# Transposing DMA transfers in place of TensorE transposes, in the mixer blocks of a bidirectional encoder layer

### What does this kernel compute?

```python
h = _rmsnorm(x, g_pre_mix)
q, k, v, g, u, sv, a_ret, a_sgu = jnp.split(h @ w_in, ...)
# retention, chunks of 128 positions, one scan in each direction
s = jnp.einsum('bhncd,bhnmd->bhncm', q, k) * dmat
intra = jnp.einsum('bhncm,bhnme->bhnce', s, v)
cross = jnp.einsum('bhncd,nbhde->bhnce', q * xi, r_prev)
o = _layernorm(fwd + flip(bwd)).reshape(B, S, 1024)
y_ret = (o * jax.nn.silu(g)) @ w_ret_o
y_sgu = (gelu(u) * spatial(_layernorm(gelu(sv)))) @ w_sgu_o
x = x + _rmsnorm((sigmoid(a_ret) * y_ret + sigmoid(a_sgu) * y_sgu) @ w_out, g_post_mix)
out = x + _rmsnorm(_conv_gated_mlp(_rmsnorm(x, g_pre_ffn), ...), g_post_ffn)
```

### Which lines change?

Keys are stored in HBM as rows of tokens, [4096, 512]. ScalarE issues one transposing transfer of 512 rows into kT for each block: the first ahead of the block's U evictions, the later ones at t = 16 of the block before. For each chunk ScalarE issues a transposing transfer of `on` (128x1024 bf16, SBUF to SBUF) into a new ring yT of two, at t = 4, 9, 14, 19, and VectorE reads yT in place of the PSUM bank. TensorE's transposes of keys and of `on`, ScalarE's evictions of the keys, and their places in the plan of PSUM banks go.

```diff
--- before.py
+++ after.py
@@ -79,7 +79,7 @@
     rb_scr = dscr("rb_scr", [NCHUNK, 128, D])
     x1_scr = dscr("x1_scr", [S, D], F32)
     v_scr = dscr("v_scr", [NST, 128, CPS * D])
-    k_scr = dscr("k_scr", [NST, 128, CPS * 512])
+    k_scr = dscr("k_scr", [S, 512])
     h_scr = dscr("h_scr", [NST, 128, 4096])
 
     def w_cols(k):
@@ -144,7 +144,7 @@
             rope = ring1("rope", 2, [128, T])
             kc = sb1("kc", [128, CPS, 512], BF16)
             kz = sb1("kz", [128, CPS, 512], BF16)
-            kT = sb1("kT", [128, CPS, 4, 128], BF16)
+            kT = sb1("kT", [128, 4, T], BF16)
             v8 = sb1("v8", [128, CPS, D], BF16)
             rbc = ring1("rbc", 2, [128, D], BF16)
             R32 = sb1("R32", [128, 4, 256])
@@ -156,6 +156,7 @@
             on = ring1("on", 2, [128, D], BF16)
             PT = ring1("PT", 2, [128, 512], BF16)
             xr = ring1("xr", 2, [128, D])
+            yT = ring1("yT", 2, [128, 8, 128], BF16)
             ss = ring1("ss", 4, [128, 2])
             st6 = ring1("st6", 2, [128, 4, 6])
             mv = ring1("mv", 2, [128, 4, 2])
@@ -188,11 +189,10 @@
 
             s_aset, s_vset, s_pset, s_z, s_g = sem("s_aset"), sem("s_vset"), sem("s_pset"), sem("s_z"), sem("s_g")
             p_ht, p_k, p_v, p_kv = sem("p_ht"), sem("p_k"), sem("p_v"), sem("p_kv")
-            p_sv, p_q, p_kt, p_wo, p_u, p_g = (sem("p_sv"), sem("p_q"), sem("p_kt"), sem("p_wo"), sem("p_u"), sem("p_g"))
-            p_ar, p_as, p_so, p_ro, p_s, p_o, p_yt, p_sp = (sem("p_ar"), sem("p_as"), sem("p_so"), sem("p_ro"),
-                                                            sem("p_s"), sem("p_o"), sem("p_yt"), sem("p_sp"))
-            a_sq, a_xn, a_v, a_rb, a_gs, a_kt, a_u = (sem("a_sq"), sem("a_xn"), sem("a_v"), sem("a_rb"), sem("a_gs"),
-                                                      sem("a_kt"), sem("a_u"))
+            p_sv, p_q, p_wo, p_u, p_g = (sem("p_sv"), sem("p_q"), sem("p_wo"), sem("p_u"), sem("p_g"))
+            p_ar, p_as, p_so, p_ro, p_s, p_o, p_sp = (sem("p_ar"), sem("p_as"), sem("p_so"), sem("p_ro"),
+                                                            sem("p_s"), sem("p_o"), sem("p_sp"))
+            a_sq, a_xn, a_v, a_rb, a_gs, a_u = (sem("a_sq"), sem("a_xn"), sem("a_v"), sem("a_rb"), sem("a_gs"), sem("a_u"))
             a_tg, a_tr, a_ts, a_on, a_wsq = sem("a_tg"), sem("a_tr"), sem("a_ts"), sem("a_on"), sem("a_wsq")
             v_hT, v_rm, v_R, v_st, v_ag, v_z, v_qm, v_qa = (sem("v_hT"), sem("v_rm"), sem("v_R"), sem("v_st"),
                                                             sem("v_ag"), sem("v_z"), sem("v_qm"), sem("v_qa"))
@@ -206,6 +206,7 @@
             d_wst = sem("d_wst")
             d_cast = sems("d_cast", len(BLK) - NW)
             d_kst, d_vst, d_rbst, d_hst = sem("d_kst"), sems("d_vst", 4), sems("d_rbst", 2), sems("d_hst", 2)
+            d_kt, d_yt = sem("d_kt"), sems("d_yt", 2)
             d_h, d_k, d_v, d_rp, d_rbc, d_xr = sem("d_h"), sem("d_k"), sem("d_v"), sem("d_rp"), sems("d_rbc", 2), sems("d_xr", 2)
 
             plan = {}
@@ -253,7 +254,6 @@
                     break
                 for h in range(4):
                     place(('Q', j, h), BIG, v_qm, 4 * j + h + 1)
-                    place(('KT', j, h), SMALL, a_kt, 4 * j + h + 1)
                     for b in (2 * h, 2 * h + 1):
                         place(('U', j, b), BIG, a_u, 8 * j + b + 1)
                 for t in range(-1, 24):
@@ -279,9 +279,6 @@
                     if t in SPAT_AT:
                         b = SPAT_AT.index(t)
                         place(('SP', j, b), SMALL, v_y, 8 * j + b + 1)
-                    if t in YT_AT:
-                        c = YT_AT.index(t)
-                        place(('YT', j, c), SMALL, v_yr, 4 * j + c + 1)
                 for b in range(8):
                     place(('SO', j, b), BIG, v_m1, 8 * j + b + 1)
                     place(('RO', j, b), BIG, v_m2, 8 * j + b + 1)
@@ -361,7 +358,7 @@
                         e.wait_ge(v_hT, 4 * u + 4)
                         e.dma_start(out=h_scr[s], in_=hTb[s % 2][:].rearrange("p k t -> p (k t)")).then_inc(d_hst[s % 2], 16)
                     e.wait_ge(g_rot, 2 * r + 2)
-                    e.dma_start(out=k_scr[s][:, c * 512:(c + 1) * 512], in_=kc[:, c, :]).then_inc(d_kst, 16)
+                    e.dma_start(out=k_scr[i * 128:(i + 1) * 128, :], in_=kc[:, c, :]).then_inc(d_kst, 16)
                     e.wait_ge(a_v, 2 * r + 2)
                     e.dma_start(out=v_scr[s][:, c * D:(c + 1) * D], in_=v8[:, c, :]).then_inc(d_vst[c], 16)
                     if r >= 2:
@@ -449,8 +446,8 @@
                         if j + 1 < NST:
                             load_rope(j + 1)
                             e.wait_ge(g_kz, NCHUNK + 4 * j + 4)
-                            e.wait_ge(p_kt, 4 * j + 4)
-                            e.dma_start(out=kc[:].rearrange("p c n -> p (c n)"), in_=k_scr[j + 1]).then_inc(d_k, 16)
+                            e.dma_start(out=kc[:], in_=k_scr[(j + 1) * T:(j + 2) * T, :].rearrange(
+                                "(c p) n -> p c n", p=128)).then_inc(d_k, 16)
                         load_w(j, 'RO0')
                         load_w(j, 'SO1')
                         if j + 1 < NST:
@@ -549,11 +546,6 @@
                     e.wait_ge(*wready(j, 'Q'))
                     for h in range(4):
                         featmm(p_q, ('Q', j, h), wslot(j, 'Q'), h, hT)
-                        if j > 0:
-                            e.wait_ge(d_k, 16 * j)
-                        else:
-                            e.wait_ge(g_rot, 2 * NCHUNK)
-                        trans(p_kt, ('KT', j, h), kc[:, h, :], 4)
                         for b in (2 * h, 2 * h + 1):
                             e.wait_ge(*wready(j, 'U%d' % (b // 4)))
                             featmm(p_u, ('U', j, b), wslot(j, 'U%d' % (b // 4)), b, hT)
@@ -571,10 +563,11 @@
                         i = 4 * j + c
                         if (t + 1) % 5 == 0 and c < CPS:
                             e.wait_ge(v_qa, 4 * j + 4)
-                            e.wait_ge(a_kt, i + 1)
+                            if c == 0:
+                                e.wait_ge(d_kt, 16 * (j + 1))
                             free(e, 'S', i)
                             for h in range(4):
-                                ins = e.matmul(bank('S', i)[:, h * 128:(h + 1) * 128], lhsT=kT[:, c, h, :],
+                                ins = e.matmul(bank('S', i)[:, h * 128:(h + 1) * 128], lhsT=kT[:, h, c * 128:(c + 1) * 128],
                                                rhs=qT[:, h, c * 128:(c + 1) * 128], start=True, stop=True)
                             ins.then_inc(p_s, 1)
                             if i < KV0:
@@ -615,10 +608,6 @@
                                 ins = e.matmul(bank('SP', j, b)[:, c * 128:(c + 1) * 128], lhsT=z_of(c)[:, b * 128:(b + 1) * 128],
                                                rhs=wspT[:, b // 2, :], start=True, stop=True)
                             ins.then_inc(p_sp, 1)
-                        if t in YT_AT:
-                            c = YT_AT.index(t)
-                            e.wait_ge(a_on, 4 * (4 * j + c) + 4)
-                            trans(p_yt, ('YT', j, c), on[c % 2], 8)
                     for b in range(8):
                         if b == 0:
                             e.wait_ge(g_y, 8 * j + 8)
@@ -643,6 +632,11 @@
                         e.wait_ge(p_ht, q - 1)
                     act(out=on[q % 2][:], in_=xst[q % NX], func=AF.Identity, scale=ss[q % 4][:, 1:2])._wait_ge(
                         g_rs, 2 * q + 2).then_inc(a_xn, 1)
+
+                def load_kT(j):
+                    if j > 0:
+                        e.wait_ge(p_s, 4 * j)
+                    e.dma_start_transpose(out=kT[:], in_=k_scr[j * T:(j + 1) * T, :]).then_inc(d_kt, 16)
 
                 def rbf_copy(m, dst):
                     for hp in range(2):
@@ -707,9 +701,10 @@
                                     accum_out=smo[k % 2][:, n:n + 1])._wait_ge(p_wo, 2 * k + n + 1).then_inc(a_wsq, 1)
                     if j == NST:
                         break
+                    if j == 0:
+                        e.wait_ge(d_kst, 16 * NCHUNK)
+                        load_kT(0)
                     for c in range(CPS):
-                        act(out=kT[:, c, :, :], in_=bankt('KT', j, c)[:, 0:512].rearrange("p (h n) -> p h n", h=4),
-                            func=AF.Identity)._wait_ge(p_kt, 4 * j + c + 1).then_inc(a_kt, 1)
                         for b in (2 * c, 2 * c + 1):
                             if b == 0 and j > 0:
                                 e.wait_ge(g_y, 8 * j)
@@ -740,12 +735,19 @@
                             rbf_copy(KV0 + i, Rbf[(i + 1) % 2])
                         if t % 5 == 3 and c < CPS:
                             if i >= 2:
-                                e.wait_ge(p_yt, i - 1)
+                                e.wait_ge(d_yt[c % 2], 16 * (i // 2))
```

(11 more changed lines are left out.)

### What does the profiler show before the change?

The page is one execution under the profiler, slowest core; times in us unless marked ns, Lnnn a source line. Parts: engine busy times, 40 slices in busy tenths (PEclk is TensorE's granted clock), DMA queues, the critical chain, the costliest instruction groups (busy, mean ns, idle before and its releaser), DMA issues. The chain is left out here.

```text
span 2447.6 us, 40964 instructions; the slowest of 8 cores (2423.5 to 2447.6 us)
## 1 busy us (share of the span) xinstructions
PE 2225.2 (91%) x14069; PEld 1325.1 (54%) x14069; DVE 1312.0 (54%) x2155; ACT 961.0 (39%) x1674; POOL 1026.1 (42%) x1703
## 2 busy tenths in 40 slices
PE   3776799889999999999999926899999999999998
PEld 2333345344444545454545415677777777777774
DVE  2544455364646455463736325666666666666662
ACT  4444433232323324241423224554445454544442
POOL 2343343352635353544535322344444444444443
PEclk9988899999999999999999968999999999999999
DMA  9999999959686776767685385011111111111112
GB/s 179 240 247 216 184 188 236 204 206 211 245 193 236 192 241 180 246 182 224 207 234 191 112 251 171 19 36 53 54 60 63 59 52 53 53 53 44 36 36 86
DMA packets 137478, 365.47 MB, mean 149 GB/s; under 512 B 17984, under 2 KB 76992, under 8 KB 117056
## 3 DMA queue, kind: packets, MB, share of 16 engines
q1 hardware_dynamic: 99232, 324.55, 41.7%
q0 software_dynamic: 38048, 38.31, 12.5%
HBM read 333.23 MB, written 97.78 MB: 176 GB/s over the span
## 5 line engine op out<-in xcount | busy, mean ns | idle before, releaser
L1361 DVE SCALAR_TENSOR_TENSOR acc<-pb,cw,acc 128x512 f32<-128x512 f32 x704 | 526.6, 750 | 354.4 <-ACT acc L1301 317.1
L1222 PE MATMUL pb<-HB,WUP 128*128 128x258 bf16 x5632 | 679.3, 273 | 37.5 <-DVE acc L1361 34.5
L1222 PEld LDWEIGHTS pb<-HB,WUP 128*128 128x128 bf16 x5632 | 545.7, 97 | 187.4 <-issue 52.5
L481 PE MATMUL pb<-hT,wbuf 128*128 128x512 bf16 x2304 | 533.5, 381 | 22.9 <-DVE tmp L852 15.0
L1410 POOL TENSOR_TENSOR actT<-acc 128x128 bf16<-128x128 f32 x704 | 298.8, 456 | 514.3 <-DVE acc L1361 497.8
L1301 ACT ACTIVATE acc<-pb,cb,cw 128x512 f32<-128x512 f32 x352 | 273.6, 778 | 446.1 <-PE pb L1222 446.1
L481 PEld LDWEIGHTS pb<-hT,wbuf 128*128 128x128 bf16 x2304 | 219.5, 98 | 261.0 <-issue 31.5
L1240 PE MATMUL pb<-WDN,actT 128*128 128x512 bf16 x1408 | 354.3, 379 | 0.0
L1240 PEld LDWEIGHTS pb<-WDN,actT 128*128 128x128 bf16 x1408 | 136.6, 98 | 100.5
L1058 POOL TENSOR_TENSOR sg<-tmp 128x512 bf16<-128x512 f32 x64 | 80.9, 1265 | 221.2 <-DVE tmp L923 221.2
L779 DVE SCALAR_TENSOR_TENSOR R<-R,dc,pb 128x256 f32<-128x256 f32 x240 | 100.5, 475 | 129.5 <-ACT Rbf L649 82.3
(11 more groups left out here) (142 smaller groups left out, 2532.3 us busy)
## 6 DMA issues: line engine op xcount, KB each, us to landing
wbuf<-wblk SPq DMA_DIRECT2D x131, 1024.0 KB, 7.4
xb<-x_scr SPq DMA_DIRECT2D x64, 512.0 KB, 4.1
xr<-x SPq DMA_DIRECT2D x32, 512.0 KB, 6.3
x_scr<-xr SPq DMA_DIRECT2D x32, 512.0 KB, 5.9
out<-xb SPq DMA_DIRECT2D x32, 512.0 KB, 2.7
sg<-x SPq DMA_DIRECT2D x22, 512.0 KB, 11.1
wup_b<-w_up POOLq DMA_DIRECT2D x11, 1024.0 KB, 25.2
WUP<-wup_b SPq DMA_DIRECT2D x11, 1024.0 KB, 13.9
```

Source lines behind the costliest of these rows:

```text
L481: ins = e.matmul(bank(*key), lhsT=w[:, kb, (b % 4) * 128:(b % 4) * 128 + 128], rhs=rhs[:, kb, :], start=(kb == 0), stop=(kb == 7))
L1222: ins = e.matmul(pairs[K % 2][:, t * 512:t * 512 + 258], lhsT=WUP[:, kb, ch * 128:(ch + 1) * 128], rhs=HB[j % 2][:, kb, t * 256:t * 256 + ...
L1361: stt(out=a[:], in0=u[:, :, tap:tap + 256], scalar=cw[:, ch, tap:tap + 1], in1=a[:], op0=ALU.mult, op1=ALU.add).then_inc(f_cv, 1)
```

### How long did it take before?

| | |
|---|---|
| time, median of 3 | 2445.78 us (2445.26 to 2473.76) |
| profiled execution | 2449.14 us, span of its slowest core 2447.6 us |
| TensorE (PE) busy | 2225.2 us, 91% of the span |
| VectorE (DVE) / ScalarE (ACT) / GpSimd (POOL) busy | 1312.0 / 961.0 / 1026.1 us |
| granted TensorE clock of the cores | 0.966 to 0.972 |
| mixer block, 740 to 852 us: PE / DVE / ACT / POOL busy | 109.43 / 62.04 / 40.02 / 53.01 us of 112.00 |
| same stretch: granted clock, DMA share, rate | 1.00, 0.67, 200 GB/s |

### Did it help?

New time over old: 1.0775, so slower.

| | before | changed |
|---|---|---|
| time, median | 2450.18 us (5 runs) | 2794.65 us (5 runs, 2628.42 to 2927.81) |
| ratio | | 1.0775, interval 1.0711 to 1.0839 |
| profiled execution | 2449.14 us | 2654.01 us, span of its slowest core 2652.5 us |
| TensorE busy, share of the span | 2225.2 us, 91% | 2213.1 us, 83% |
| first mixer activation to first MLP up-product, core 0 | 331.9 to 1449.1, 1117.2 us | 334.4 to 1660.3, 1325.9 us |

The medians hold executions in which the cores of a die ran at a lower clock (three of the changed kernel, one of the kernel before); the ratio and all that follows leave those out. The change is 7.75% slower, and the last two rows say where: the mixer blocks take 208.7 us more on core 0, the MLP nothing.

What follows compares the result with a forecast made beforehand. TensorE was taken to set the mixer blocks' time: 2446 us, less 21 for removed transposes, plus 34 for late last chunks in seven blocks, gave about 2459 us, range 2424 to 2550.

Steps and rivals of the forecast that it cites:

- The place: Mixer block's last chunk: transfer issued about 829.9, due by about 836.4, is the tight one; first three have several us slack.
- The bound on the gain: TensorE in mixer blocks: 48 transposes of 55 ns removed, 2.6 us a block, 21 us in eight blocks, 0.9%.
- The step that failed: Last chunk's transfer: twice plain times, 13.6 + 5.2 us, landing at 841.2, 4.8 us late, 34 us in seven blocks.
- the sum: Whole kernel: 2446 - 21 + 34, about 2459 us.
- The slower outcome that the prediction named: Transposing transfers three times plain hold TensorE 14 us in seven blocks, about 99 us, 2525 us; slower by over 2%: 0.33.
- Queue order: ScalarE's queue: next block's keys, issued about 822.4, stand ahead of the last yT; the two land one after the other.

### Why was the prediction wrong?

**The cause.** The changed kernel is 7.75% slower because the transposing transfer of each block's last chunk of retention output, which has about 6 us before TensorE needs it, is issued about 2 us after GpSimd's weight casts (transfers that GpSimd issues at the end of a block and that turn the MLP's f32 weights to bf16) and runs beside them: on core 0 it takes 16 to 36 us. Alone on the engines it took 3.1 us. TensorE waits for it 148 us in the mean of the cores. With the keys' transfer moved behind it that wait was still 133 us; with the casts then held until it had landed, and nothing else changed, 2.0 us (4.8 to 7.3 us to land), and the time 2501 us in a single execution instead of 2605 to 2615.

**What held.** The place was right: the last chunk's transfer holds TensorE in every block, and the earlier ones much less (on core 0 only block 0's add 12 us; on core 6 the second chunks of later blocks add 22.9 us). The bound on the gain, eight blocks of 48 transposes at 55 ns, 21 us, was not measured by itself; nothing speaks against it. The end of the mixer fits the waits: on core 0 TensorE's waits for yr, for the first block's keys, for ScalarE's late activations and for VectorE's PT (the masked scores, behind a late chunk in VectorE's program) add up to 222.7 us; less the 27.4 us of the four waits that led before, and less the 21 us taken away, that is 174 of the measured 208.7. Part of the rest is the lower clock after each wait, 2.2 us in the block read (5.67 us for two groups that took 3.45), some 18 us if all eight blocks are like it. About 16 us are not assigned.

**The step that failed.** The prediction priced a transposing transfer at twice a plain one, a fixed factor, whatever else the DMA engines carry, and so had the last chunk 4.8 us late in seven blocks, 34 us in all. On core 0 TensorE waited 10.7 to 31.9 us, in eight blocks, 21.9 in the mean. There is no such factor. With quiet engines 256 KB landed in 3.1 us, and the shortest landing of the keys' 512 KB was 5.2 us (core 2), near the plain 2.6 and 6.8 us. Beside the casts the same transfers took 16 to 36 us and a median of 26.9 us (core 0). Nor did the sum have the first block's keys, for which TensorE waited 11.3 to 24.9 us over the cores. The slower outcome that the prediction named, three times the plain time and 2525 us, has the same fault and is too small as well: the changed kernel took 2628 and 2654 us.

**What could have been read.** The trace of before shows when the casts start and how long they last, in the block that the prediction worked out:

```profile
826.34 1.78 POOL L937 DMA_DIRECT2D wup_b<-w_up  x2
```

```profile
wup_b<-w_up POOLq DMA_DIRECT2D x2, 1024.0 KB, 30.4
```

The last chunk's transfer was to be issued at 829.9 and needed by 836.4; from 826.34 on the casts are under way for 30 us. The prediction looked at the queue that the transfer is issued from, not at what else runs on the same 16 engines in those 6 us.

**Queue order.** It named the keys' transfer, ahead in the same queue, as what makes the last chunk late. With it moved behind, the time fell by 31 us of about 190 (two executions each) and the wait from 148 to 133 us. With the keys taken out of the transfers altogether the kernel was still 6.76% slower than before, and with the keys alone on them 1.06% slower, 26 us. Block 0's keys, fetched while weight casts run, would be most of that: TensorE waited 23.1 us for them on the slowest core.

**How the casts do it.** Two stretches of 6 us on core 0, by queue: packets, MB, share of the 16 engines' time. First a transposing transfer beside the casts, with SyncE's loads held back (1010 to 1016 us), then one beside SyncE's loads, with the casts held back (727 to 733 us):

```profile
q0 software_dynamic: 931, 0.94, 91.7%
q10 hardware_dynamic: 927, 0.23, 29.5%
```

```profile
q1 hardware_dynamic: 144, 1.05, 57.4%
```

Beside the casts (q0) the transposing queue (q10) got as many packets as they did, 927 to 931, but of 250 bytes against 1010, and so a fifth of the bytes. Over all last chunks of that run the ratio of the two counts, by the microsecond, is 1.00 in the median. The Trainium skill states such turns: by "DMA: Bandwidth & Descriptors", section on queues, rings and completion order, each engine goes round its queues packet by packet. The trace agrees with these two counts.

An estimate from the rows: a cast's packet took 95 ns of an engine (91.7% of 16 engines for 6 us, over 931). One before each of the transfer's 1056 packets (0.26 MB) makes 6.3 us on 16 engines, which with 3.1 us for the transfer alone is 9.4; beside the last block's single cast it took 7.6 to 10.0 us. SyncE's load of 1 MB (q1) has 144 packets, so it can step in less often, 3.4 us in all (57.4% of 6 us). That such turns are the whole of the 16 to 36 us, beside casts and loads at once, is not shown.

Plain loads can make a transposing transfer late too. On core 6 of the changed kernel the second chunk of a block took 17 us with no packet of the casts on the engines, beside 2.55 MB of SyncE's loads, and TensorE stood 8.11 us behind VectorE, which waited for it (the queues list no q0 from 1002 to 1019 us, and 722 packets of q1):

```profile
1001.86 2.24 ACTq L748 DMA_TRANSPOSE yT<-on  x1
1018.75 1.23 DVE L914 SCALAR_TENSOR_TENSOR yr<-yT,sg 128x1024 bf16<-128x1024 bf16 x1 [10.00 <-DMA yT<-on]
1020.78 0.58 PE L570 MATMUL pb<-qT,kT 128*128 128x128 bf16 x4 [8.11 <-DVE tmp L906]
```

In that execution 15 of the 56 second chunks from the second block on (eight cores) took 8.5 to 17.8 us without a packet of the casts.

The Trainium skill ("Advanced Engine Details and Errata", X-Bar Transpose (TRN2)) says that transposing DMAs are as fast as plain ones on this chip. The trace agrees, nearly, where the engines are quiet (3.1 us for 256 KB, 2.6 for a plain load of that size), and not beside the casts (16.4 us for the same, with no keys in the queue).

**What is left with the casts held.** That single execution is 1.5% above the kernel before beside it. Block 0's keys cost 23.2 us on core 0, and TensorE's wait for VectorE to clear the banks of the output product rose from 11.3 to 40.5 us. GpSimd's own wait for the residual's loads rose there too, from 41.7 to 72.3 us, which fits casts that now run later, into those loads; no run shows that by itself.

### What carries over to other kernels?

A transfer put in place of work on the bottleneck engine is priced by what the DMA engines do between its issue and its deadline, not by its size alone: list every queue's transfers in that stretch, those of many small packets above all (here the casts), and take the landing time from a stretch as full as that one. Work with tens of us to spare (here the next block's keys) can go to transfers at little cost; work with 6 us to spare can not, unless the stretch is cleared for it. Clearing it moves the cost: the loads that were held came late themselves.

### What did the runs show of the hardware that was not expected?

- The same transposing transfer of 256 KB landed in 3.1 us at its shortest and 35.8 us at its longest in one execution.
- With SyncE's loads running in both, the last chunk's transfer landed in 14.9 to 29.1 us beside GpSimd's casts and in 4.8 to 7.3 us with them held back. With SyncE's loads held back instead it took 7.6 to 19.4 us.
- Beside casts, the transposing queue moved packet for packet as many as they did (927 to 931 in 6 us), with packets a quarter as large.
- Second chunks took up to 17.8 us beside SyncE's plain loads, with no packet of the casts on the engines.
- While the keys' transfer ran, plain loads of SyncE slowed too: on core 0 the next v took 25.3 us (7.6 before), hT 22.9 (14.0 before). With the keys' transfer behind the last yT, v took 4.7 to 8.0 us over the cores.
- Issuing a transposing transfer held ScalarE 1.25 us as a rule, and 15.65 us where the keys' transfer ahead was still under way; four gate activations were late by it, and TensorE's waits for ScalarE's evictions on core 0 came to 15.9 us.
